# Norm weights of expert input and output as PSUM rows made by TensorE, and a ring of 13 row places in place of 11

### What does this kernel compute?

```python
def rms_norm(x, g):
    xf = x.astype(jnp.float32)
    y = xf * lax.rsqrt(jnp.mean(xf * xf, axis=-1, keepdims=True) + EPS)
    return (y * g.astype(jnp.float32)).astype(x.dtype)

def peer_channel_mixer(hn, w_peer_query, peer_sub_keys, peer_u, peer_v):
    q = (hn @ w_peer_query).reshape(B, S, PEER_HEADS, 2, PEER_HALF_DIM)
    sub_scores = jnp.einsum('bshpd,hpnd->bshpn', q, peer_sub_keys)
    ...                                   # top 16 of each half, top 16 of the 256 sums
    expert_idx = jnp.take_along_axis(cand_i, best_pos, axis=-1)   # 8 heads x 16 per token
    gates = jax.nn.softmax(best_s, axis=-1)
    def one_block(args):
        u = peer_u[ib]
        a = jax.nn.gelu(jnp.einsum('thkd,td->thk', u, xb), approximate=False)
        v = peer_v[ib]
        return jnp.einsum('thk,thkd->td', a * gb, v)

h = h + hybrid_mixer(rms_norm(h, norm_mix_g[l]), ...)
h = h + memory_cross_attention(rms_norm(h, norm_mem_g[l]), mem, ...)
h = h + peer_channel_mixer(rms_norm(h, norm_ffn_g[l]), ...)
return rms_norm(h, final_norm_g)
```

### What was edited?

PE makes a row of norm weights in both banks of `tp` when it is wanted: it transposes a column that is read as 128 equal columns, eight times, so that every partition holds the 1024 weights. DVE reads that row from PSUM in `peer_row` and in `finish_scale`, and its two counts on `drained` take the place of the signals of before. The two SBUF rows and their loads (1 MB with the copies to all partitions) go, one small load of the final weights as columns comes, and the ring has 13 places. For the last tile the output row of weights is transposed after the last product of the list.

```diff
 BEATS = SLOTS // 2
-RING = 11
+RING = 13
 WRING = 5
...
 TURNS = {"latents": 1, "conv": 1, "q": 2, "k": 2, "attention": 1, "mem_input": 2, "mem_query": 2,
-         "mem_probs": 2, "mem_output": 2, "peer_input": 2, "peer_0": 2, "peer_1": 2, "peer_00": 1, "peer_01": 1, "memory_keys": 4}
+         "mem_probs": 2, "mem_output": 2, "peer_input": 2, "peer_0": 2, "peer_1": 2, "peer_00": 1, "peer_01": 1, "memory_keys": 4, "expert_gain": 2,
+         "final_gain": 2}
 
...
          + gemm("mem_out") + [("mem_add",), ("turn", "peer_input"), ("gain", "peer_input"), ("peer_root",),
-                              ("peer_row",)]
+                              ("turn", "expert_gain"), ("peer_row",)]
          + gemm("peer_00") + [("quarter_copy", 0)] + gemm("peer_01", 0, 1)
...
                   (58, ("mem_add",)), (59, ("turn", "peer_input")), (60, ("gain", "peer_input")), (61, ("peer_root",)),
+                  (62, ("turn", "expert_gain")),
                   (63, ("peer_row",)), *chunks("peer_0", 63, 65, 66, 68, 69, 71, 72, 74),
...
         steps += placed(0, 1, (0, ("expert_input",)))
-        steps += placed(-1, 3, (0, ("finish_add",)), (1, ("finish_root",)), (3, ("finish_scale",)),
+        steps += placed(-1, 3, (0, ("finish_add",)), (1, ("finish_root",)), (2, ("turn", "final_gain")), (3, ("finish_scale",)),
                         (5, ("store",)))
...
             program += [(t, "rows", at // 3, at % 3)] + steps
-    return program
+    return program + [(TILES - 1, "turn", "final_gain")]
 
...
         for fill in fills:
-            turn = 0 if busy else 1 - turn
+            turn = fill[2] if fill[1] in ("expert_gain", "final_gain") else 0 if busy else 1 - turn
             number[fill] = len(at)
...
         w_kv_up = sb("w_kv_up", [P, HEADS * (NOPE + VDIM)])
-        ffn_g = sb("ffn_g", [P, D])
-        final_g = sb("final_g", [P, D])
+        final_gT = sb("final_gT", [P, KT])
         latent_g = sb("latent_g", [P, Q_RANK + KV_RANK])
...
         g23 = g[:, 2:4, :].rearrange("p b n -> p (b n)")
+        tp_row = tp[:, :, :].rearrange("p b n -> p (b n)")
         conv_sum = tp[:, 1, :]
...
         h_remembered = sem("h_remembered")
-        hn_ready = sem("expert_input_ready")
         hn_in_psum = sem("expert_input_in_psum")
...
             return filled, BANK_NUMBER[t, what, n] + 1
+
+        def expert_row(t):
+            return drained, BANK_NUMBER[t, "expert_gain", 1] + 1
 
...
                         (iota[:, :], dram["iota"].to_broadcast([P, TOPK])),
-                        (ffn_g[:, :], dram["norm_ffn_g"].to_broadcast([P, D])),
-                        (final_g[:, :], dram["final_norm_g"].to_broadcast([P, D])),
+                        (final_gT[:, :], dram["final_gT"]),
                         (sub_keysT[:, :, :], dram["sub_keysT"])])
...
             def expert_input(t):
-                act.wait_ge(hn_ready, t + 1)
+                act.wait_ge(*expert_row(t))
                 if t:
...
             def peer_copy(t, half):
-                act.wait_ge(hn_ready, t + 1)
+                act.wait_ge(*expert_row(t))
                 act.wait_ge(*used_all(t, f"peer_{half}"))
                 act.activation(row_b[:, :], g01, ACT.Copy, scale=rinv[:, 3:4]).then_inc(pq_saved, 1)
 
             def quarter_copy(t, n):
-                act.wait_ge(hn_ready, t + 1)
+                act.wait_ge(*expert_row(t))
                 act.wait_ge(*used_all(t, f"peer_0{n}"))
...
             def store(t):
-                act.wait_ge(y_normed, of_tile(t, 2, 2))
+                act.wait_ge(drained, BANK_NUMBER[t, "final_gain", 1] + 1)
                 act.dma_start(out[t * P:(t + 1) * P, :], y[:, t % 2, :]).then_inc(stored, 16)
...
                 if first_of(t):
-                    dve.wait_ge(loaded["experts"], 64)
+                    dve.wait_ge(loaded["experts"], 48)
                 dve.wait_ge(norm_root_ready, of_tile(t, 2, 2))
                 note(dve.reciprocal(rinv[:, 3:4], root[:, 3:4]))
                 settle()
-                dve.scalar_tensor_tensor(row_of(t), y[:, t % 2, :], rinv[:, 3:4], ffn_g[:, :], ALU.mult, ALU.mult) \
-                   .then_inc(hn_ready, 1)
+                dve.wait_ge(*bank_filled(t, "expert_gain", 1))
+                dve.scalar_tensor_tensor(row_of(t), y[:, t % 2, :], rinv[:, 3:4], tp_row, ALU.mult, ALU.mult) \
+                   .then_inc(drained, 2)
 
...
                 if s == 0:
-                    dve.wait_ge(hn_ready, t + 1)
+                    dve.wait_ge(*expert_row(t))
                 if s == (HN_IN_SBUF if t else 0):
...
                 dve.reciprocal(f_rinv, f_root).then_inc(y_normed, 1)
-                dve.wait_ge(y_normed, of_tile(t, 2, 1))
-                dve.scalar_tensor_tensor(y[:, t % 2, :], y[:, t % 2, :], f_rinv, final_g[:, :], ALU.mult, ALU.mult) \
-                   .then_inc(y_normed, 1)
+                dve.wait_ge(y_normed, t + 1)
+                dve.wait_ge(*bank_filled(t, "final_gain", 1))
+                dve.scalar_tensor_tensor(y[:, t % 2, :], y[:, t % 2, :], f_rinv, tp_row, ALU.mult, ALU.mult) \
+                   .then_inc(drained, 2)
 
...
                 number = BANK_NUMBER[t, what, n]
-                if BANK_AFTER[number] is not None:
+                if what == "expert_gain":
+                    is_drained(t, "peer_input", 1)
+                elif BANK_AFTER[number] is not None:
                     pe.wait_ge(drained, BANK_AFTER[number] + 1)
...
                     fill(t, what, 0, row_blocks(row_b, 1))
+                elif what in ("expert_gain", "final_gain"):
+                    g_t = ffn_gT if what == "expert_gain" else final_gT
+                    if first_of(t):
+                        pe.wait_ge(loaded["experts"], 48)
+                    for n in range(2):
+                        fill(t, what, n, [g_t[:, 4 * n + b:4 * n + b + 1].to_broadcast([P, P]) for b in range(4)])
                 elif what == "attention":
...
                 if n == 0:
-                    pe.wait_ge(loaded["experts"], 64)
+                    pe.wait_ge(loaded["experts"], 48)
                 is_drained(t, f"peer_0{n}")
...
         "q_latent_g": a["q_latent_g"], "kv_latent_g": a["kv_latent_g"],
-        "norm_ffn_g": a["norm_ffn_g"], "final_norm_g": a["final_norm_g"].reshape(1, D),
+        "final_gT": columns(a["final_norm_g"]),
         "conv_wT": np.ascontiguousarray(a["conv_w"][0, :, 0, :].reshape(TAPS, CT, P).transpose(2, 1, 0)),
...
```

### What did one profiled run look like?

One profiled execution on the slowest core, in us unless ns is written; L12 is line 12 of the kernel. 1 busy time (PEld: TensorE's weight loads), 2 busy tenths in 40 slices (PEclk: granted clock), 3 DMA queues, 4 the chain that ended last, 5 costly groups with the idle time before them and its releaser, 6 DMA issues.

```text
span 1756.6 us, 14485 instructions
## 1 busy us (share of the span) xinstructions
PE 1292.9 (74%) x3748; PEld 628.7 (36%) x3748; DVE 1276.1 (73%) x2671; ACT 679.8 (39%) x1913; POOL 1044.8 (59%) x1033
## 2 busy tenths in 40 slices
PE   7998877967767677887768667996777756555555
PEld 3444334643323333653423323663333311111111
DVE  1910668888656877979655877979665998988776
ACT  1322335753422434954322243974323232222221
POOL 1000256776655666777665666776665677777774
PEclk9999998999999888999888978999899976876886
DMA  9364899999999999999999999999999999999997
GB/s 324 119 244 135 306 409 409 392 409 410 409 408 410 409 395 410 390 396 409 409 409 409 409 394 393 406 388 410 409 410 409 409 409 409 409 408 407 408 409 276
DMA packets 188833, 667.00 MB, mean 380 GB/s; under 512 B 22352, under 2 KB 26832, under 8 KB 188496
## 3 DMA queue, kind: packets, MB, share of 16 engines
q0 software_dynamic: 147456, 536.94, 77.2%
q1 hardware_dynamic: 40720, 127.06, 19.3%
q10 hardware_dynamic: 576, 2.10, 0.3%
HBM read 663.91 MB, written 2.10 MB: 379 GB/s over the span
## 4 chain that ended last, share of the span: by engine, by line
DMA 39%; PE 25%; POOL 14%; ACT 8%; issue 7%; DVE 7%; SPq 0%; DVEq 0%; ACTq 0%; POOLq 0%
DMA ring<-in_peer_v,idx 29%; POOL ring L644 14%; PE acc L1517 9%; DMA ring<-in_peer_u,idx 7%; PE g L1340 4%; ACT arena L778 2%; DVE ring L1219 2%; PE g L1333 2%; PE acc L1333 2%; DMA wring<-in_w_in 1%; PE tp L1455 1%; DVE y L1236 1%; PE tp L1279 1%; PE g L1322 1%; PE g L1326 1%
## 5 line engine op out<-in xcount | busy, mean ns | idle before, releaser
L1517 PE MATMUL acc<-ring,diag 128*128 128x512 f32 x1024 | 614.3, 732 | 349.3 <-DMA ring<-in_peer_v,idx 319.4
L644 POOL DMA_INDIRECT ring<-in_peer_u,idx x512 | 524.1, 1024 | 508.8 <-DVE idx L1185 192.6
L1219 DVE CUSTOM_DVE_ANT_0 ring<-ring,g 128x1024 f32<-128x1024 f32 x500 | 604.2, 1215 | 76.2 <-DMA ring<-in_peer_u,idx 73.6
L644 POOL DMA_INDIRECT ring<-in_peer_v,idx x512 | 514.4, 1005 | 183.8 <-issue 137.9
L1517 PEld LDWEIGHTS acc<-ring,diag 128*128 128x128 f32 x1024 | 209.7, 224 | 672.2 <-issue 604.1
L1236 DVE SCALAR_TENSOR_TENSOR y<-ring,weight,y 128x1024 f32<-128x1024 f32 x196 | 251.4, 1283 | 178.1 <-DMA ring<-in_peer_v,idx 166.7
L874 ACT ACTIVATE gelu_a<-a_all 128x2 f32<-128x2 f32 x256 | 51.6, 202 | 647.3 <-DVE a_all L1219 646.7
L1340 PE MATMUL g<-wring,ta 128*128 128x512 f32 x608 | 285.5, 611 | 11.0 <-ACT ta L793 7.7
L1340 PEld LDWEIGHTS g<-wring,ta 128*128 128x128 f32 x608 | 119.8, 199 | 167.9 <-issue 149.6
L778 ACT ACTIVATE arena<-ident,conv_wT 128x128 f32<-128x128 f32 x372 | 116.7, 388 | 41.2 <-PE tp L1455 40.8
L877 ACT ACTIVATE weight<-gate,gelu_a 128x1 f32<-128x1 f32 x512 | 123.0, 287 | 8.4
(11 more groups left out here) (198 smaller groups left out, 1096.3 us busy)
## 6 DMA issues: line engine op xcount, KB each, us to landing
wring<-in_w_peer_query SPq DMA_DIRECT2D x56, 512.0 KB, 6.8
wring<-in_w_in SPq DMA_DIRECT2D x32, 512.0 KB, 8.2
wring<-in_w_mix_out SPq DMA_DIRECT2D x32, 512.0 KB, 7.1
wring<-in_w_mem_q SPq DMA_DIRECT2D x32, 512.0 KB, 7.2
wring<-in_w_mem_out SPq DMA_DIRECT2D x32, 512.0 KB, 6.8
wring<-in_w_mem_kv SPq DMA_DIRECT2D x16, 512.0 KB, 4.6
ring<-in_peer_u,idx POOLq DMA_INDIRECT x512, 10.4
ring<-in_peer_v,idx POOLq DMA_INDIRECT x512, 10.4
```

Source lines behind the costliest of these rows:

```text
L644: pool.indirect_dma_start(ring[:, number % RING, :], None, dram[table], bass.IndirectOffsetOnAxis(ap=idx[:, t % 2, s:s + 1], axis=0)) \
L1219: dve.tensor_tensor_reduce(out=ring[:, number % RING, :], in0=ring[:, number % RING, :], in1=row_of(t) if in_sbuf else g23, scale=1.0, sca ...
L1517: ins = pe.matmul(acc[:, b * 512:(b + 1) * 512], diag[:, n % DIAGS, :], ring[:, number % RING, b * 512:(b + 1) * 512], start=beat == 0, st ...
```

### How fast was the old version?

| | us |
|---|---|
| median of three runs | 1759.91 |
| lowest, highest | 1757.41, 1761.58 |
| the profiled execution | 1758.68 |
| its span | 1756.6 |
| PE busy | 1292.9 (74%) |
| DVE busy | 1276.1 (73%) |
| ScalarE busy | 679.8 (39%) |
| GpSimd busy | 1044.8 (59%) |
| moved by DMA | 667.00 MB, mean 380 GB/s |

### Did it help?

New time over old: 0.9964, so close to no change.

The changed kernel took 1755.16 us in the median of nine runs (1751.65 to 1757.57), the kernel before 1761.58 us beside it (nine runs, 1757.41 to 1763.39). The ratio is 0.9964, with a 95% interval of 0.9952 to 0.9976: faster by 0.36%, some 6.3 us. The profiled execution took 1754.01 us, its span is 1752.2 us.

What follows compares the result with a forecast made beforehand. From 198 us on the prediction took the DMA transfers as the bound. It added 1.1 us before the first gather and took off 4 us for two more ring places: 1759.9 + 1.1 - 4 = 1757.0 us, range 1751 to 1762.

Steps and rivals of the forecast that it cites:

- The case given the largest chance: Whole kernel: faster by over 0.2%, chance 0.44, against 0.43 for within 0.2% and 0.13 for slower.
- 1.1 us of cost: First tile, before the first gather: eight new transposes delay the query product and the weights behind it by 1.1 us.
- 4 us of gain: Gathers from 198 us on: two more ring places win back 4 us of some 6 us lacking in thin stretches.
- Two more places only help where the queue runs thin: Gathers from 198 us on: almost every wait for a ring place, 160.7 us behind PE included, costs nothing.
- I expect 4 us of the 6 back: Some ten 20 us stretches lack DMA share, some 6 us in all; two more places return 4 us.
- the lower GB/s beyond the lower share is small packets and stays: Thin stretches: rate lost beyond the lost DMA share comes from small packets, and the change wins none of it back.
- 1.1 us later for the first gather: First tile: transposes before the query product delay its chunks, the freed weight places and everything behind by 1.1 us.
- The dropped 1 MB at "nothing": Around 110 us: no longer loading the 1 MB of broadcast norm weights gains nothing.
- while PE had its weights: Around 110 us, when the broadcast was loaded, PE was not short of weights, so dropping it gains nothing.
- At the end the eight transposes fit: End of the kernel: the eight transposes fit beside the add and the root and cost nothing.
- the feared cost of holding both banks: Strongest way to the other side: transposes wanting both banks hold up DVE once a tile, longer queue refills nothing; 1763 us.

### Why the prediction came out near the time, and where its steps missed

The prediction gave 1757 us, 0.16% under its 1759.9 us, with a range of 1751 to 1762 us. Measured were 1755.16 us and a ratio of 0.9964 (0.9952 to 0.9976), so the direction held and the gain was about twice the one summed up. The case given the largest chance, faster by over 0.2%, came in, though the sum itself lay inside 0.2%. That the time came within 2 us of the forecast is in part luck: the kernel before took 1761.58 us beside the changed one and not 1759.9 us, which hid 1.7 us of a miss of 3.4 us in the gain. The two terms that missed, 1.1 us of cost and 4 us of gain, both made the gain too small.

**The main cause is the longer queue of gathers.** The changed kernel with its ring cut back from 13 to 11 places took 1761.48 us, a ratio of 1.0006 (0.9993 to 1.0018) to the kernel before: the whole gain was gone, and with it 1.0006 - 0.9964 = 0.42%, 7.4 us, is what two places are worth, give or take some 3 us by the two intervals. With 12 places the ratio was 0.9972, with 9 it was 1.0141. The median time from issue to landing was 8.4, 10.3, 11.7 and 13.0 us with 9, 11, 12 and 13 places, from 11 on a block's 1.3 us for each place. GpSimd waited for PE as long as before (147.1, 159.4 and 159.8 us in three traces with 13 places, against 160.7 and 167.4 us), so no wait was removed. The DMA engines only had enough queued work to run through it: from 320 to 340 us they moved 409, 408 and 409 GB/s in the three traces with 13 places, and 370, 406 and 381 in the three with 11.

**"Two more places only help where the queue runs thin": right, but not at every thin place.** The time that the transfers lost between 220 and 1720 us, counted in stretches of 20 us as the GB/s lacking against 409.5, was 15.3, 20.0 and 20.9 us in three traces with 11 places. With 13 places (the changed kernel, the same with the two dropped loads put back, and the same with 16 transposes more in the first tile) it was 10.7, 11.6 and 10.5 us. The means differ by 18.7 - 10.9 = 7.8 us. From the first gather to the last block's product the same traces differ by 6.8 us, so about 1 us of the 7.8 is not in the time: at the very end the last block is taken in 6.8 to 6.9 us after the bulk of the transfers with 13 places, and 4.5 to 5.4 us after it with 11. The stretches at 620, 740 and 1140 us did not gain: they lost 6.9 us together with 11 places and 6.3 us with 13, more than half of all that was still lost.

**"I expect 4 us of the 6 back": the term that was sized too small.** It was read from the lack of DMA share, the busy share of the DMA engines, which the page puts at 1.03 where nothing disturbs them. The first trace of before lacks 7.2 us of it in 18 stretches, not 6 us in some ten, and by that measure the gain is 4.0 us indeed (a mean of 9.3 us lacking with 11 places, 5.3 us with 13). The failing step was the sentence that the lower GB/s beyond the lower share is small packets and stays. From 320 to 340 us small packets are not the reason, the kernel before first, then the changed one:

```profile
DMA packets 2023, 7.40 MB, mean 370 GB/s; under 512 B 221, under 2 KB 221, under 8 KB 2021
```

```profile
DMA packets 2239, 8.18 MB, mean 409 GB/s; under 512 B 246, under 2 KB 246, under 8 KB 2237
```

The second has more packets under 2 KB, 246 in place of 221, and yet the share rose from 0.99 to 1.03, 4%, and the rate from 370 to 409 GB/s, 11%. At 740 and 1140 us too the kernel before has only 222 and 226 of them at 378 and 362 GB/s. Only at 620 us are they many, 644 before and 635 after, and there the rate did stay low (378 and 372 GB/s). Lost time had to be read from the GB/s, which gives 15.3 us for the trace of before where the share gives 7.2 us. Also one trace was taken for the kernel: its second trace lacked 10.0 us of share and not 7.2.

**"1.1 us later for the first gather" through the eight transposes: wrong.** They took the 1.06 us foreseen and stood just in front of the query product, but from the add before them to the copy behind the product it is 11.86 us in both kernels. PE had a wait of 1.76 us for a chunk of query weights there, and the transposes shortened it to 0.93 us. With 16 transposes more, 1.75 us of PE, the wait stayed at 0.85 us and the copy came 1.52 us later, so the slack was about 1 us and the change just fitted in. The first gather itself began at 198.44 and 197.53 us in two traces of the kernel before and at 197.56 us in the changed one. That difference is TensorE's clock, which came back later in the first of these traces.

**The dropped 1 MB at "nothing", as it was loaded "while PE had its weights": the picture was wrong, the price about right.** PE waited 0.67 us for weights of the memory query in one trace of before and 1.31 us in the other, and not at all in the changed kernel. But with 1.31 us of wait the first gather came at 197.53 us, as early as in the changed kernel. With the two loads put back, beside the new small one, PE waited 1.92 us, the first gather came at 199.22 us, and the ratio was 0.9979 (0.9970 to 0.9989). Of these 1.66 us, 0.64 us stand behind the making of the indices, where the loads had long landed. In the whole time the dropped loads are not seen apart: with 11 places, and so without the gain of the ring, all the rest of the change made 1.0006.

**"At the end the eight transposes fit": right.** The instructions at the end of the changed kernel, in order of time:

```profile
1740.29 1.04 PE L1286 MATMUL tp<-ident,final_gT 128*128 128x128 f32 x8
1741.16 1.88 PE L1530 MATMUL acc<-ring,diag 128*128 128x512 f32 x4
1742.12 1.28 DVE L1240 SCALAR_TENSOR_TENSOR y<-ring,weight,g 128x1024 f32<-128x1024 f32 x1 [1.20 <-DMA ring<-in_peer_v,idx]
1743.51 1.23 DVE L1255 TENSOR_TENSOR y<-acc,y 128x1024 f32<-128x1024 f32 x1
...
1747.81 1.28 DVE L1262 SCALAR_TENSOR_TENSOR y<-y,small,tp 128x1024 f32<-128x1024 f32 x1
```

PE makes the row in 1.04 us while DVE waits for the last block; from that block's product to the end of the scaled row it is 1742.12 to 1749.09 = 6.97 us. In the kernel before the same piece runs from 1746.57 to 1753.56, 6.99 us. So the piece behind the last block is unchanged, and the last block came 4.45 us earlier. In the whole trace DVE waited for the row of norm weights 2.4 us and for the one of the output 2.8 us; with 11 places the change as a whole made 1.0006, so the feared cost of holding both banks did not show in the time.

### What carries over to other kernels?

Where transfers set the time and the queue is fed through a ring, a place is worth what the transfers lose in the few stretches where issue or the freeing of places falls behind, not the sum of the waits for places. Those behind PE were 147 to 167 us here with 11 to 13 places, while the transfers lost 10.5 to 20.9 us. Read that loss from GB/s per stretch and from more than one trace, and try one place fewer: 9, 11, 12 and 13 places gave ratios of 1.0141, 1.0006, 0.9972 and 0.9964, so the next place would probably bring little. With 13 places GpSimd also waited 6.5 to 7.9 us in all for the indices of the next tile, and 0.9 to 2.4 us with 11, so it already runs against another limit there. SBUF held by broadcast constants can be bought back with a few transposes (1.06 us for 4 KB per partition) wherever TensorE has a wait to put them in, and such a wait is used up: 1.06 us was free in the first tile, the next 1.75 us cost 1.52.

### What did the runs show of the hardware that was not expected?

- The DMA share hides half of the loss. In the trace of the kernel before, a stretch at a share of 1.00 moved 376 to 382 GB/s and one at 0.99 moved 362 to 371, against 407 to 412 GB/s at 1.03. The GB/s fell by two to three times what the share fell.
- Gathers of 512 KB take GpSimd 0.94 us and 0.30 us between two, so 0.524 MB in 1.24 us, 423 GB/s at most, only 3% above what the DMA engines moved. In the stretch from 740 to 760 us four of 15 took 1.3 to 1.9 us, waiting for nothing that the profile shows, and 15 in 20 us are 393 GB/s. The dip there stays with 13 places. The Trainium skill, "DMA: Bandwidth & Descriptors", section "SWDGE vs HWDGE vs iDMA", says that for transfers issued from GpSimd one of its cores computes the descriptors in software. That GpSimd is busy for 0.94 us with each gather fits this, but no run here tests it.
- The deeper queue of gathers did not clearly slow the loads of weights on SyncE's queue. From issue to landing they took 6.8 us in the kernel before and 6.9 us in the changed one for the peer query weights, 7.1 and 7.2 us for the mixer's output weights, and 8.2 and 7.4 us for the input weights; over all traces the last are 7.5 to 8.2 us with 11 places and 7.4 to 8.8 us with 13. The Trainium skill, the same page, section "Queues, rings and completion order", says that each DMA engine takes turns between its queues packet by packet. By that rule the length of one queue need not hold up another, and these times agree.
- TensorE's granted clock was 0.50 to 0.52 (0.50 is 1.2 of 2.4 GHz) from 149 to 152 us, in the first tile's cross attention, after a stretch in which TensorE was busy for 1.1 to 2.0 of 4 us, in two traces of the kernel before and one of the changed kernel. The moment at which it came back moved a product of 16 matmuls between 5.13 and 6.77 us for the same kernel. The long one began 0.69 us earlier, so the end of the product, and with it the first gather, moved by about 0.9 us.
